# A hybrid decoder layer on eight cores: fetches and LayerNorm affine parts in another order, decay logits on 32 rows a head, a sigmoid through a hyperbolic tangent

## What was changed

- The constants (identity and mask) are issued from ACT's queue as its first transfer instead of from SP's queue behind x, and TensorE and VectorE wait at the start for the constants alone; the decay weights get a semaphore of their own, which TensorE waits for at the first decay logits.
- SP issues the positions of the later groups ahead of the x tiles of group 1 instead of behind them.
- The eight fp32 affine parts of LayerNorm 1 (the ones that made R32) stand behind the relus 8 to 15 of the first MLP half instead of ahead of relu 0.
- The rank-16 activations stand on rows 32h to 32h+15 for each head h (the projection now has 128 columns of weights instead of 16), with the row of ones made by an add, and two decay-logit matmuls stand side by side on rows of their own; their PSUM tiles are claimed in pairs.
- In group 1 the spreads and logarithms of the softmax sums go to other key tiles, and the normalised output of a pair of heads is made one pair later.
- sigmoid(r) by exp, ln and exp becomes tanh(r/2), with (t + 1) * r in VectorE's product; the factor 2 is taken out by the RMS norm with its epsilon times 4. One exp of a single column follows the last tanh of each pair.

```diff
--- before.py
+++ after.py
@@ -99,10 +99,10 @@
 PV_LNIN_G, PV_LNIN_B, PV_LN1_G, PV_LN1_B, PV_LN2_G, PV_LN2_B = 0, 8, 16, 24, 32, 40
-PV_BGATE, PV_GLAG, PV_QG, PV_KVG, PV_INVF = 48, 64, 72, 75, 77
+PV_BGATE, PV_GLAG, PV_QG, PV_KVG, PV_INVF, PV_ONE = 48, 64, 72, 75, 77, 78
 BLOCKS = [
-    ('BA', 8, 512), ('BQ', 8, 400), ('KVK', 2, 1024), ('KVV', 2, 1024),
+    ('BA', 8, 512), ('BQ', 8, 512), ('KVK', 2, 1024), ('KVV', 2, 1024),
     ('WQB0', 3, 1024), ('WQB1', 3, 1024),
@@ -131,6 +131,12 @@
     return whole[:-2] + [m[0], whole[-2], m[1], whole[-1], m[2]]
+def sums_places(g):
+    return [((1, 2), (2, 2), 2), ((2, 5), (4, 6), -1), ((2, 4), (3, 5), 5), ((2, 4), (3, 5), 5)][g]
@@ -217,8 +223,9 @@
             T.ring((kind, g, c), 'A' if kind == 'mg' else 'H', A if kind == 'mg' else H)
-            if kind == 'my' and c % 2 == 0:
-                T.ring(('z', g, c // 2), 'H', H)
+            if kind == 'my' and c % 4 == 0:
+                for h in (c // 2, c // 2 + 1):
+                    T.ring(('z', g, h), 'H', H)
         for pair in range(2):
@@ -275,7 +282,7 @@
     pv_d = nc.dram_tensor("pvec", [P, NPV], F32, kind="ExternalInput").ap()
-    wa2_d = nc.dram_tensor("wa2", [17, 512], F32, kind="ExternalInput").ap()
+    wa2_d = nc.dram_tensor("wa2", [P, 128], F32, kind="ExternalInput").ap()
     cst_d = nc.dram_tensor("cst", [P, 256], F32, kind="ExternalInput").ap()
@@ -304,8 +311,8 @@
         PV = sb("PV", [P, NPV], F32)
-        WA2 = sb("WA2", [17, 512], F32)
-        A17 = sb("A17", [17, 512], F32)
+        WA2 = sb("WA2", [P, 128], F32)
+        A4 = sb("A4", [P, TG], F32)
         NBG = sb("NBG", [P, 16], F32)
@@ -321,7 +328,7 @@
         w_in = [sem(f"weights_in{i}") for i in range(NSLOT)]
-        const_in, pv_in = sem("constants_in"), sem("parameters_in")
+        const_in, pv_in, wa_in = sem("constants_in"), sem("parameters_in"), sem("decay_weights_in")
         x_in = [sem(f"x_in{i}") for i in range(4)]
@@ -524,7 +531,7 @@
-            pe.wait_ge(const_in, 32)
+            pe.wait_ge(const_in, 16)
             rb = [Rb[:, kc, :] for kc in range(8)]
@@ -549,7 +556,7 @@
                 proj(('krs', g), wv, 128, rb)
-                proj(('alr', g), wq, 384, rb, m=16)
+                proj(('alr', g), wq, 384, rb)
                 wv, s, n = weights('KVK', g)
@@ -644,8 +651,8 @@
                         ins.then_inc(T.fills('o', g, p), 1)
-                    if p > 0 and i in ((1, 2) if g == 0 else (2, 4)):
-                        spread_sums(p - 1, int(i > (1 if g == 0 else 2)))
+                    if p > 0 and i in sums_places(g)[0]:
+                        spread_sums(p - 1, sums_places(g)[0].index(i))
                 denominators(len(blocks) - 1)
@@ -655,11 +662,15 @@
                     branch_tile('my', g, c)
-                    if c % 2 == 0:
-                        h = c // 2
-                        claim('z', g, h)
+                    if c % 4 == 0:
+                        pe.wait_ge(wa_in, 16)
                         pe.wait_ge(*T.done('alr', g))
-                        e.matmul(T[('z', g, h)], WA2[0:17, h * P:(h + 1) * P], A17[0:17, :], start=True, stop=True).then_inc(T.fills('z', g, h), 1)
+                        for h in (c // 2, c // 2 + 1):
+                            claim('z', g, h)
+                        for h in (c // 2, c // 2 + 1):
+                            rows = slice(32 * h, 32 * h + 32)
+                            e.matmul(T[('z', g, h)], WA2[rows, :], A4[rows, :], start=True, stop=True).then_inc(T.fills('z', g, h), 1)
@@ -786,9 +797,9 @@
-            def rstd(key, nfeat, ready, t=1):
+            def rstd(key, nfeat, ready, t=1, times=1.0):
                 act.wait_ge(*T.full(*key))
-                e.activation(TMP[:, t, :], T[key], AF.Ln, bias=RMS_EPS, scale=1.0 / nfeat).then_inc(T.empties(*key), 1)
+                e.activation(TMP[:, t, :], T[key], AF.Ln, bias=RMS_EPS * times, scale=times / nfeat).then_inc(T.empties(*key), 1)
                 act.wait_ge(*T.done(*key))
@@ -861,8 +872,9 @@
             def gla_rstd(g, h):
                 act.wait_ge(*(T.done('go', g, h - 2, 1) if h >= 2 else (log_sum, 4 * g + 4)))
-                rstd(('gstat', g, h), 256, g_rstd, h % 2)
+                rstd(('gstat', g, h), 256, g_rstd, h % 2, 4.0)
@@ -884,9 +896,11 @@
                         act.wait_ge(*T.done('my', g, 4 + tt))
-                    n = act.step(e.activation(t, T[('r', g, c)], AF.Exp, scale=-1.0))
-                    act.wait_step(n)
-                    sigmoid_tail(t, r_sig)
+                    e.activation(t, T[('r', g, c)], AF.Tanh, scale=0.5).then_inc(r_sig, 1)
+                    if tt == 3:
+                        act.step(e.activation(LST[:, pair, 15:16], ONES[:, 0:1], AF.Exp))
                     act.wait_ge(*T.done('kv', g, pair, tt))
@@ -956,6 +970,7 @@
+            e.dma_start(out=CST[:, :], in_=cst_d[:, :]).then_inc(const_in, 16)
             e.dma_start(out=PV[:, :], in_=pv_d[:, :]).then_inc(pv_in, 16)
@@ -996,10 +1011,9 @@
                         ln_rstds(g - 1, 2, 0)
-                    if p > 0 and i == (2 if g == 0 else 3):
-                        log_sum_of(g, 2 * p - 2)
-                    if p > 0 and i == (2 if g == 0 else 5):
-                        log_sum_of(g, 2 * p - 1)
+                    for hl in range(2):
+                        if p > 0 and i == sums_places(g)[1][hl]:
+                            log_sum_of(g, 2 * p - 2 + hl)
                 log_sum_of(g, 6)
@@ -1015,15 +1029,16 @@
                 norm_by_halves(g, 1, lambda a, c: ln1_affine(g, a, c))
-                for c in range(8):
-                    act.wait_ge(h_ready, h_count(g, 1, c, 1))
-                    e.activation(R32[:, c, :], R32[:, c, :], AF.Identity, bias=pvc(PV_LN1_B + c), scale=pvc(PV_LN1_G + c)).then_inc(ln_out, 1)
                 for hf in range(2):
...
                         e.activation(TMP[:, j % 4, :], T[('f1', g, hf, j // 4, j % 4)], AF.Relu).then_inc(T.empties('f1', g, hf, j // 4, j % 4), 1)
+                        if hf == 0 and j >= 8:
+                            c = j - 8
+                            act.wait_ge(h_ready, h_count(g, 1, c, 1))
+                            e.activation(R32[:, c, :], R32[:, c, :], AF.Identity, bias=pvc(PV_LN1_B + c), scale=pvc(PV_LN1_G + c)).then_inc(ln_out, 1)
                     if hf == 0 and g + 1 < NG:
@@ -1272,7 +1287,6 @@
             e.memset(Sbf[:, :, :], 0.0)
-            e.memset(A17[:, :], 1.0)
             e.memset(ELAST[:, :], 1.0)
@@ -1287,7 +1301,7 @@
             x_normalise_first(3)
-            dve.wait_ge(const_in, 32)
+            dve.wait_ge(const_in, 16)
             dve.wait_ge(pv_in, 16)
@@ -1326,7 +1340,8 @@
                 dve.wait_ge(*T.full('alr', g))
-                e.tensor_copy(A17[0:16, :], T[('alr', g)][0:16, :]).then_inc(T.empties('alr', g), 1)
+                e.tensor_scalar(A4[:, :], T[('alr', g)], pvc(PV_ONE), None, ALU.add).then_inc(T.empties('alr', g), 1)
                 for h in range(1, 8, 2):
@@ -1355,12 +1370,16 @@
                             attention_sums(g, p - 1)
-                        if p > 0 and i == (2 if g == 0 else 5):
+                        if p > 0 and i == sums_places(g)[2]:
                             attention_out(g, p - 1)
+                        if p > 1 and i == 0 and sums_places(g)[2] < 0:
+                            attention_out(g, p - 2)
                         if i in (1, 2) and g > 0:
...
                 attention_sums(g, 3)
+                if sums_places(g)[2] < 0:
+                    attention_out(g, 2)
                 attention_out(g, 3)
@@ -1388,7 +1407,7 @@
                         dve.wait_ge(r_sig, 8 * g + c + 1)
-                        e.tensor_tensor(r_slot(c), r_slot(c), T[('r', g, c)], ALU.mult).then_inc(T.empties('r', g, c), 1)
+                        e.scalar_tensor_tensor(r_slot(c), r_slot(c), 1.0, T[('r', g, c)], ALU.add, ALU.mult).then_inc(T.empties('r', g, c), 1)
                 e.tensor_copy(ELAST[:, :], TMP[:, 4:8, TG - 1:TG].rearrange("p a b -> p (a b)")).then_inc(e_kept, 1)
@@ -1457,12 +1476,15 @@
-            def keep_rope():
+            def fetch_positions():
...
                     e.dma_start(out=POSB[32 * q:32 * q + 32, :], in_=pos_d[0:1, q * TG:(q + 1) * TG].partition_broadcast(32)).then_inc(pos_in, 16)
+            def keep_rope():
                 sp.wait_ge(sin_raw, 2)
@@ -1478,14 +1500,15 @@
             fetch_x(0)
-            e.dma_start(out=CST[:, :], in_=cst_d[:, :]).then_inc(const_in, 16)
-            e.dma_start(out=WA2[:, :], in_=wa2_d[:, :]).then_inc(const_in, 16)
+            e.dma_start(out=WA2[:, :], in_=wa2_d[:, :]).then_inc(wa_in, 16)
             for g in range(NG):
...
                         e.dma_start(out=R32[:, c, :], in_=h_d[c * P:(c + 1) * P, g * TG:(g + 1) * TG]).then_inc(h_back, 16)
+                if g == 0:
+                    fetch_positions()
                 if g + 1 < NG:
@@ -1539,7 +1562,7 @@
```

(7 more changed lines are left out.)

## The program it belongs to

```python
def gla(...):   # gated linear attention, 4 heads, dk 128, dv 256
    log_a = jax.nn.log_sigmoid((a_lr @ w_gla_a2 + b_gla_a2).astype(jnp.float32)) / GLA_TAU   # rank 16
    ...
    o_gla = rms_norm(o_gla.transpose(0, 2, 1, 3), gla_norm_g.reshape(GLA_HEADS, GLA_HV))
    y_gla = (o_gla * jax.nn.silu(r_g)) @ w_o_gla

cos, sin = rope_tables(positions)
h = layer_norm(x, ln_in_g, ln_in_b)
# token mixer: gla beside causal softmax attention (8 heads), each gated by a sigmoid, then w_out
h = layer_norm(DEEPNORM_ALPHA * h + mix, ln1_g[l], ln1_b[l])
ff = jnp.square(jax.nn.relu(h @ w_ff1[l])) @ w_ff2[l]      # hidden width 4096
h = layer_norm(DEEPNORM_ALPHA * h + ff, ln2_g[l], ln2_b[l])
```

## The kernel as it stood

| | |
|---|---|
| time, median of 3 runs | 1554.58 us (1534.61 to 1680.14) |
| time of the profiled execution | 1538.42 us |
| its span, slowest core | 1536.4 us (cores 1517.9 to 1536.4) |
| PE busy | 1372.1 us (89%), granted clock 0.970 |
| ACT busy | 803.0 us (52%) |
| DVE busy | 748.9 us (49%) |
| DMA, mean | 125 GB/s |
| chain that ended last | PE 71%, ACT 10%, DVE 7%, issue 6%, DMA 5% |

### Its profile

One profiled execution on the slowest core, in us unless ns is written; L12 is line 12 of the kernel. 1 busy time (PEld: TensorE's weight loads), 2 busy tenths in 40 slices (PEclk: granted clock), 3 DMA queues, 4 the chain that ended last, 5 costly groups with the idle time before them and its releaser, 6 DMA issues.

```text
span 1536.4 us, 23096 instructions; the slowest of 8 cores (1517.9 to 1536.4 us)
## 1 busy us (share of the span) xinstructions
PE 1372.1 (89%) x7376; PEld 652.2 (42%) x7376; DVE 748.9 (49%) x1347; ACT 803.0 (52%) x1349; POOL 81.0 (5%) x156
## 2 busy tenths in 40 slices
PE   2869988689988998899998998989999999988996
PEld 1323446234433444544433344544443334436455
DVE  4743456436464355636264345563645334555234
ACT  2447576214455766713347677561445767657125
POOL 0000000000000000000000000000000000000000
PEclk9989999889998999999999999999999999999998
DMA  6535758958682756898792276699777216656781
GB/s 143 94 58 88 132 102 158 210 107 150 134 177 60 132 112 116 183 181 142 154 175 58 56 138 110 110 207 167 135 156 152 56 28 124 123 103 117 138 157 63
DMA packets 42469, 192.40 MB, mean 125 GB/s; under 512 B 4961, under 2 KB 7137, under 8 KB 25458
## 3 DMA queue, kind: packets, MB, share of 16 engines
q0 software_dynamic: 21888, 152.18, 56.8%
q1 hardware_dynamic: 20178, 38.45, 8.1%
q10 hardware_dynamic: 288, 0.30, 0.2%
HBM read 327.62 MB, written 15.47 MB: 223 GB/s over the span
## 4 chain that ended last, share of the span: by engine, by line
PE 71%; ACT 10%; DVE 7%; issue 6%; DMA 5%; DVEq 0%; SPq 0%; ACTq 0%; POOLq 0%
PE psb L432 48%; PE psb L644 4%; PE psb L681 4%; PE psb L594 3%; PE psb L455 2%; PE psb L598 2%; DMA ws<-wstream 2%; DMA TMP<-pos 2%; DMA WA<-wa 1%; ACT Sbf L893 1%; DVE Sst L1157 1%; ACT R L1020 1%; PE psb L607 1%; PE psb L622 1%; DVE xin L1109 1%
## 5 line engine op out<-in xcount | busy, mean ns | idle before, releaser
L432 PE MATMUL psb<-Rb,ws 128*128 128x512 bf16 x2096 | 489.9, 388 | 36.8 <-ACT TMP L1026 20.3
L432 PE MATMUL psb<-AR,ws 128*128 128x512 bf16 (+1 forms) x2432 | 470.2, 347 | 24.6 <-DVE R L1424 16.6
L432 PEld LDWEIGHTS psb<-AR,ws 128*128 128x128 bf16 x2432 | 235.6, 98 | 241.7 <-issue 42.7
L432 PEld LDWEIGHTS psb<-Rb,ws 128*128 128x128 bf16 x2096 | 204.0, 99 | 299.1 <-issue 81.5
L1026 ACT ACTIVATE TMP<-psb 128x512 f32<-128x512 f32 x128 | 74.0, 594 | 227.1 <-PE psb L432 207.5
L996 ACT ACTIVATE AR<-psb 128x1024 bf16<-128x1024 f32 (+1 forms) x144 | 139.0, 974 | 77.9 <-PE psb L598 75.9
L1443 POOL DMA_DIRECT2D ws<-wstream x152 | 80.8, 532 | 1411.6 <-PE psb L432 1273.3
L1407 DVE TENSOR_TENSOR AR<-TMP 128x512 bf16<-128x512 f32 x128 | 86.2, 688 | 100.6 <-ACT TMP L1026 100.4
L644 PE MATMUL psb<-AR,V 128*128 128x512 bf16 (+3 forms) x320 | 86.5, 362 | 33.7 <-DVE AR L1355 18.0
L923 ACT ACTIVATE AR<-R 128x256 bf16<-128x256 f32 (+1 forms) x104 | 48.0, 461 | 120.1 <-DVE R L1239 64.9
L594 PE MATMUL psb<-AR,KT 128*128 128x512 bf16 (+3 forms) x320 | 85.3, 357 | 4.2 <-DVE TMP L1344 4.1
(11 more groups left out here) (158 smaller groups left out, 1523.5 us busy)
## 6 DMA issues: line engine op xcount, KB each, us to landing
ws<-wstream POOLq DMA_DIRECT2D x132, 1024.0 KB, 9.8
ws<-wstream POOLq DMA_DIRECT2D x8, 768.0 KB, 10.3
xin<-x SPq DMA_DIRECT2D x12, 512.0 KB, 12.7
AR<-x_features SPq DMA_DIRECT2D x12, 512.0 KB, 22.8
h_spill<-AR SPq DMA_DIRECT2D x24, 256.0 KB, 23.0
out<-TMP SPq DMA_DIRECT2D x24, 256.0 KB, 3.5
R<-h_spill SPq DMA_DIRECT2D x24, 256.0 KB, 4.5
ws<-wstream POOLq DMA_DIRECT2D x8, 512.0 KB, 9.4
```

What stands on the lines that cost most here:

```text
L432: ins = e.matmul(T[key][0:m, 0:cols.stop - cols.start], wv[:, kc, col0:col0 + m], rhs[kc][:, cols], start=(kc == 0), stop=(kc == n - 1))
```

## Forecast, written ahead of the run

TensorE, busy for 89% of the span, was taken to bound the kernel. The terms 7.5 + 17 + 7.2 - 2 + 3 + 1 gave about 34 us, from 1538 to 1504 us, range 1484 to 1531.

## On the chip

The edit cost 3.0% of the run time.

The changed kernel is slower: 1581.64 us (median of 4 runs, 1574.91 to 1592.64) against 1544.80 us, a ratio of 1.0297 with a 95% interval of 1.0247 to 1.0348. The forecast was 1504 us. The 1544.80 us are the median of four executions, one of them (1680.14 us) in a slower state that several kernels here fell into now and then, and every ratio is taken from executions outside it.

A forecast was written before the change was run, and what follows sets the result against it.

The forecast's parts named there:

- The start: TensorE's first transposes wait 27.2 us for the decay weights; constants early on another queue were to give 7.5 us of 9.
- The relus' wait: After LayerNorm 1, TensorE's 5.1 us wait per group for the first relu was to lose about 4.2, 17 us in all.
- The positions, fetched earlier: Group 0's 16.6 us wait was to lose 7.2 us; 2 us less counted, as part of its 4.2 us is taken back.
- The decay logits in pairs: Decay logits cost 17.9 us; side by side they may take half, and 3 of 9 us were counted as gain.
- the opposing mechanism: At the decay logits, ScalarE nearly full and the first key tile waiting for the last logit's bank; 3 of 9 us counted.
- The tangent: Removes some 40 us from ScalarE, off the path; each pair adds two table loads of 1.28 us; counted as 1 us gained.
- The rival that the prediction feared: A 1.28 us table load in each of 32 r tiles on the path returns 41 us, for 1545 us; no chance of its own.
- Slower: The outcome that the whole kernel loses time, given a chance of 0.04, against 0.39 for within 2%.
- The new places of group 1's logarithms: Group 1's logarithms of the softmax sums, moved to other key tiles, were counted at nothing.

## Afterwards

### Why the prediction was wrong

**The main cause.** The change was forecast to save 34 us and cost 3% of the time, because TensorE now waits 57.1 us, in three groups, for squares that VectorE makes late, VectorE standing in its program order before a statistic of an x tile that has not landed (73.6 us of waits for x, against 9.1 before). The moved affine parts do that. They let TensorE go on 4.9 us earlier after LayerNorm 1, and at full clock, so that a slot for weights is free 4.1 us after the one before instead of 11.0. In the kernel before, the gap between the two 1 MB weight blocks fell into the fetch of x tiles 2 and 3 of the next group; now weight blocks run beside that fetch without a gap, with x_features still ahead of x in its own queue. With that loop moved alone, in the kernel before, the same waits appear (52.4 us) and the time is 1.0105 of the kernel before; with it put back in the changed kernel they are gone (2.2 us). With the affine parts left where the change put them and that second weight block, and with it those queued behind it, held until the tiles had landed, the changed kernel took 1526.15 us, 0.9935 of the kernel before.

**The start, 7.5 us forecast.** Right. TensorE's first product of the latents began at 27.11 us instead of 35.86, 8.75 us earlier, on the slowest core of each profile. The mean of the start's wait over the eight cores fell from 23.5 to 15.9 us.

**The relus' wait, 17 us forecast.** TensorE's wait for the first relu after LayerNorm 1 fell as forecast, from 20.3 us to 1.2, once the fp32 affine parts stood behind later relus. The step that failed is the one that counted this as gained. It priced the move on ScalarE and TensorE alone, and put what TensorE's earlier progress would trigger at nothing, without a reason. What the runs showed in its place is the 57.1 us of waits for late x. The kernel before held the warning: there 1 MB blocks were issued at 265.84 and 276.84 us, x tile 2 at 274.69, the DMA engines were 0.96 busy from 275 to 281 us, and VectorE already waited 3.99 and 4.07 us for the tiles. Tile 2 took 14 us to land there and 34 in the changed kernel. The term was also too small in itself, since it left out the clock: in groups 0 to 2 the 80 matmuls behind the relu's wait took 19.35 to 19.74 us before and 17.43 in groups 0 and 1 after, 2 us a group on top of the wait.

**The positions, fetched earlier, 7.2 us forecast, with 2 us taken off.** The step was that the positions would no longer be waited for, while the table work and the x statistics remain. The wait for the positions is gone, and a rest remains: in the kernel with both causes repaired (the weight block held, the logits one head at a time) the wait of 16.6 us is 5.7. That is 10.9 us less, where 5.2 were forecast; what gave the other 5.7 was not looked into. In the changed kernel the wait is 3.9 us, with the longer wait for x ahead of it; with the affine parts alone put back it was 8.7.

**The decay logits in pairs, 3 us forecast as a gain.** The sign was wrong. The matmuls side by side do take half, 9.0 us instead of 17.9:

```profile
L673 PE MATMUL psb<-A,WA 32*128 32x512 f32 x32 | 9.0, 640 | 0.0
```

The step that failed is the price of the opposing mechanism. The text named it, that the first key tile now waits for the last logit's bank, but took only 6 of the 9 us off for it; it is 5.3 us in each group, 21.1 us. ScalarE sets the time at which that bank is free: in group 0 it works almost without a gap on gates and softplus (4.84 of the 5.30 us to 139.6) up to 138.58 us, VectorE empties the bank at 138.75, and TensorE goes on at 139.59. The pairing only moved TensorE's arrival ahead of that. The clock adds to it: after the wait in group 0 the granted clock was 0.50 (window 139.6 to 142.0) and 0.79 in the next 6 us, where the kernel before had 1.00. From the first logit to the first chunk scores TensorE took 43.34 us in group 0 instead of 38.85, 4.5 us more, though the paired matmuls save 2.2 of them. With the logits one at a time again the changed kernel took 1555.71 us instead of about 1580, a ratio of 1.0128 instead of 1.0297, and this with 8.9 us more of matmuls; in the kernel with the weight blocks held, the same step gave 0.9798 instead of 0.9935.

**The tangent, 1 us forecast as a gain.** By the rows a small loss; no run has the sigmoid's old form in the changed kernel, so it is read from the waits and not shown by itself. The state copies' wait went from 11.8 to 10.5 us, since they wait for VectorE, as the prediction said. But TensorE's wait for the gates grew from 10.2 to 16.3 us. The reason lies in the table loads; rows of the changed kernel (busy us, mean ns):

```profile
L900 ACT ACT_TABLE_LOAD x8 | 10.3, 1283 | 10.9 <-PE psb L439 10.9
...
L844 ACT ACT_TABLE_LOAD x4 | 5.1, 1283 | 0.3
```

The one-column exp behind the last tanh was followed by no load; the load came with the first logarithm, in the gate that TensorE waits for, and that wait went from 2.5 to 3.8 us in each of four groups. The Trainium skill, "ScalarE: Activation LUTs", section "Table sets: the hidden batching unit", says that exp and tanh share a set, so that the two after one another take one load. By that rule, the trace agrees: no load stands at the one-column exp. Whether a one-column logarithm in its place would hide the load was not tried. The rival that the prediction feared, a load on the path at each of the 32 r tiles, did not come: there were 8 loads at the tangents (L900), and the state copies' wait did not grow. Slower had a chance of 0.04, and of the two costs that made it so only the logits' bank was among the ways named.

**Forecast size against the repaired kernel.** With both causes taken away the changed kernel took 1504.63 us, 0.9798 of the kernel before. What was missing in the sum were two costs, one of them nowhere in it. That the repaired kernel lands on the forecast is in part luck. There the relu's wait fell by 19.1 us, with some 8 us of clock on top (2 us a group, an estimate from the rows above), where 17 were forecast, and the positions' by 10.9 where 5.2 were; the gates' longer waits (5.8 us more) and the waits for the held blocks (7.7 us against 1.4) took that back, and the logits gave nothing instead of 3 us. The new places of group 1's logarithms, forecast at nothing, were not tested apart.

**How x was delayed.** Two things were needed, and with either one taken away most of the wait went. With the 2 MB of x_features issued behind x tiles 2 and 3 instead of ahead of them in the same queue, the waits for squares were 17.2 us instead of 57.1 (ratio 1.0068). And while weights were in flight, each queue moved as many packets as the other but not as many bytes: 126 packets each from 279 to 285 us, 0.90 MB of weights against 0.23 MB of SP's queue, and 112 to 111 and 116 to 117 packets in the 6 us before and after. The kernel before shared in the same way while it had weights in flight (31 to 31 packets from 276 to 278 us), but from 278 to 282 us its weight queue was nearly empty and SP's moved 447 packets to 39, 0.99 MB in 4 us. That gap is what the earlier weight block closed. The Trainium skill, "DMA: Bandwidth & Descriptors", section "Queues, rings and completion order", says that a DMA engine goes round the queues it has work for packet by packet. By that rule, the trace agrees: equal counts while both queues have work, bytes by packet size.

### What to carry to other kernels

When a change lets the bounding engine run earlier, list the transfers that its progress releases and set them on one time axis with those released by other engines; a gain of 7 us a group closed the gap between two bulk fetches in which x had come in, and cost waits of 20 us. Where the DMA engines are full, an urgent small-packet transfer beside bulk weights needs a guard: issue it first, keep other bulk out of its queue, or hold the bulk until it has landed. And a bank ring that works with slack should be checked against the slowest emptier when tiles are allocated in pairs: the wait moves to whoever stands behind the last of the pair.

### What the runs showed of the hardware

- With both at work, the two DMA queues shared by packets, not bytes: 126 packets each from 279 to 285 us, 0.90 and 0.23 MB. With the weight queue nearly empty, SP's moved 0.38 MB in 2 us, where beside weights it moved 0.06.
- TensorE's granted clock fell during the long waits: 0.74 in 285 to 291 us, 0.50 (of 2.4 GHz, its lower level of 1.2 GHz) from 291 us on, with TensorE idle since about 282.5. After it resumed at 302.79 us the clock was 0.55 over 303 to 309 us:

```profile
291.00:297.00 6.00, 0.00 (x0) 0.00 (x0) 0.00 (x0) 0.00 (x0) 0.00 (x0) 0.50 0.98 162
...
303.00:309.00 6.00, 5.95 (x15) 1.89 (x15) 5.20 (x12) 0.42 (x2) 0.00 (x0) 0.55 0.00 0
```

  The columns are the window, its length, busy us and count of PE, PEld, DVE, ACT and POOL, the granted clock, the DMA share and GB/s. In the second window 15 matmuls of 512 columns took the 6 us in which 29 to 30 ran at full clock. A wait of 5.3 us too was followed by half clock: 32 such matmuls took 9.32 us (139.59 to 148.91), where in the kernel before 32 of them with a 0.41 us wait took 7.98 us (146.74 to 154.72).
- Two fp32 matmuls of 32 rows each on rows of their own ran side by side: four instructions took 1.13 us, where two took 1.12 before.
